# Next tile's xBC projection and conv interleaved with the current tile's SSD chunk

### What is the reference?

```python
def _token_mix(u, ...):
    proj = u @ w_in
    z, xbc, dt_raw, q, k, v = jnp.split(proj, [...], axis=-1)
    xbc = silu(conv1d_depthwise(xbc, conv_w, width=5) + conv_b)
    xs, bm, cm = jnp.split(xbc, [512, 768], axis=-1)
    dt = softplus(dt_raw + dt_bias)
    y_fwd = _ssd_chunked(xs, dt[:, :, 0], a[0], bm, cm, strict=False)
    y_bwd = flip(_ssd_chunked(flip(xs), flip(dt[:, :, 1]), a[1], flip(bm), flip(cm), strict=True))
    y = (y_fwd + y_bwd + xs * d_skip) * silu(z)
    q, k = rope(rms(q) * q_norm_w), rope(rms(k) * k_norm_w)
    y_attn = window_attention(q, k, v, sink_logit)
    return concat([rms(y) * ssd_norm_w, y_attn]) @ w_out
# _ssd_chunked, chunk 128: lmat = exp(masked cumulative sums); y_diag = (C B^T * lmat) xdt;
# states = B^T (decay * xdt); h = h * chunk_decay + states; y_off = C h * exp(cs)
# whole: ffn, token mix, ffn, each with a modulated RMS norm; 1024 wide, 8192 tokens, ffn 2816
```

### What was edited?

`xpre` and `xc` become pairs, one for each parity of the tile. The projection and conv of a tile become a list of 8 steps (projection of block cc + 1, conv of block cc). When an own tile that has a successor works its second chunk, the successor's steps are recorded between that chunk's operations: one ahead of the mask matmuls, one after each of the four mask Exps, one after the output matmuls, two after the state update. The successor then records none of its own. In such a chunk the convs use PSUM banks 6 and 7 together with the projections, the output matmuls use banks 0 and 1 instead of 6 and 7, and the z and q projection for the next chunk, which writes banks 0 and 1, is recorded after the output's sum on VectorE instead of before the mask matmuls. The far tiles and the first own tile record their steps as before.

```diff
         u2w = [WA.alloc([KC, 260], BF16) for _ in range(2)]
-        xpre = WA.alloc([8, 260], BF16)
-        xc = WA.alloc([8, 256], BF16)
+        xpres = [WA.alloc([8, 260], BF16) for _ in range(2)]
+        xcs = [WA.alloc([8, 256], BF16) for _ in range(2)]
         PB = 2
...
         own_next = {}
         _own = [(n_t_, tj_ * 2 + ci_, ci_) for n_t_, tj_ in enumerate(tile_order) if tj_ < NT2 // 2 for ci_ in (0, 1)]
         for a_, b_ in zip(_own[:-1], _own[1:]): own_next[a_[1]] = (b_[0], b_[2])
+        xbc_done = set()
+        zq_pending = [None]
+
+        def xbc_steps(n_t_, far_, shared_):
+            uw_ = u2w[n_t_ % 2]; uk_ = ("u2w", n_t_ % 2); par_ = n_t_ % 2
+            xc_ = xcs[par_]; xp_ = xpres[par_]
+            ncc_ = 6 if far_ else 8
+
+            def xproj(cc):
+                b = 6 + cc % 2
+                for kc in range(KC):
+                    mm(ps[b][:, 0:260], win[:, kc, 512 + cc * 128:512 + (cc + 1) * 128], uw_[:, kc, :], kc == 0, kc == KC - 1,
+                       ["win", uk_], [PSK(b)])
+                cp("dve" if far_ else "act", xp_[:, cc, :], ps[b][:, 0:260], [PSK(b)], [("xpre", par_, cc)])
+
+            def xconv(cc):
+                b = (6 if shared_ else 4) + cc % 2
+                for k in range(5):
+                    mm(ps[b][:, 0:256], DG[:, cc, k, :], xp_[:, cc, k:k + 256], k == 0, k == 4, ["DG", ("xpre", par_, cc)], [PSK(b)])
+                act(xc_[:, cc, :], ps[b][:, 0:256], AF.Silu, [PSK(b), "sm"], [("xc", par_, cc)], bias=sm[:, O_CB + cc:O_CB + cc + 1])
+
+            steps = []
+            for cc in range(ncc_):
+                def f(cc=cc):
+                    if cc == 0: xproj(0)
+                    if cc + 1 < ncc_: xproj(cc + 1)
+                    xconv(cc)
+                steps.append(f)
+            return steps
+
         load_u2w(tile_order[0], 0)
         for n_t, tj in enumerate(tile_order):
             far = tj >= NT2 // 2
             uw = u2w[n_t % 2]; uk = ("u2w", n_t % 2)
             if n_t + 1 < len(tile_order): load_u2w(tile_order[n_t + 1], n_t + 1)
-            ncc = 6 if far else 8
-
-            def xproj(cc):
-                b = 6 + cc % 2
-                for kc in range(KC):
-                    mm(ps[b][:, 0:260], win[:, kc, 512 + cc * 128:512 + (cc + 1) * 128], uw[:, kc, :], kc == 0, kc == KC - 1,
-                       ["win", uk], [PSK(b)])
-                cp("dve" if far else "act", xpre[:, cc, :], ps[b][:, 0:260], [PSK(b)], [("xpre", cc)])
-
-            def xconv(cc):
-                b = 4 + cc % 2
-                for k in range(5):
-                    mm(ps[b][:, 0:256], DG[:, cc, k, :], xpre[:, cc, k:k + 256], k == 0, k == 4, ["DG", ("xpre", cc)], [PSK(b)])
-                act(xc[:, cc, :], ps[b][:, 0:256], AF.Silu, [PSK(b), "sm"], [("xc", cc)], bias=sm[:, O_CB + cc:O_CB + cc + 1])
-
-            xproj(0)
-            for cc in range(ncc):
-                if cc + 1 < ncc: xproj(cc + 1)
-                xconv(cc)
-            XC = [("xc", i) for i in range(8)]
+            par = n_t % 2
+            xc = xcs[par]; xpre = xpres[par]
+            if n_t not in xbc_done:
+                for f in xbc_steps(n_t, far, False): f()
+            XC = [("xc", par, i) for i in range(8)]
+            xsteps = []
+            if (not far) and n_t + 1 < len(tile_order):
+                xsteps = xbc_steps(n_t + 1, False, True)
+                xbc_done.add(n_t + 1)
+
+            def xstep():
+                if ovl and xsteps: xsteps.pop(0)()
             for ci in ((1, 0) if far else (0, 1)):
                 c = tj * 2 + ci; pb = c % PB
                 own = not far; halo = (c == NH)
+                ovl = own and ci == 1 and len(xsteps) > 0
+                bY, bO = (0, 1) if ovl else (6, 7)
                 tc0 = ci * 128
                 ucols = slice(2 + tc0, 2 + tc0 + 128)
                 xcols = slice(tc0, tc0 + 128)
...
+                    tr(psb[3][:, i * 128:(i + 1) * 128], xc[:, i, xcols], ident_bf, [("xc", par, i)], [PSK(3)])
                 if own:
                     cp("act", qf[pb], ps[1][:, 0:512], [PSK(1)], [("qf", pb)])
                     act(szb[pb], ps[0][:, 0:512], AF.Silu, [PSK(0)], [("szb", pb)])
                     dma(SZ[c], szb[pb], [("szb", pb)], [("SZ", c)], ("szs", pb))
                     nxt = own_next.get(c)
-                    if nxt is not None: emit_zq(*nxt)
+                    if nxt is not None:
+                        if ovl: zq_pending[0] = nxt
+                        else: emit_zq(*nxt)
                 if own or halo:
                     cp("act", kfb[pb], ps[2][:, 0:128], [PSK(2)], [("kfb", pb)])
...
                     for g in range(2):
                         mm(ps[2][:, 256 + g * 128:256 + (g + 1) * 128], xc[:, 4 + g, xcols], xc[:, 6 + g, xcols], True, True, XC, [PSK(2)])
                     dma(CTS[c].rearrange("p (g l) -> p g l", l=128), xc[:, 6:8, xcols], XC, [("CTS", c)], "cts")
+                    xstep()
                     for mi, (dr, g, msk, rhsm, CBd) in enumerate(combos):
                         bS = 4 + mi % 2
                         for r in range(4):
                             mm(ps[bS][:, r * 128:(r + 1) * 128], lT[mi][:, r, :], rhsm, True, True, [("lT", mi)], [PSK(bS)])
                         act(exs[mi], ps[bS][:, 0:512], AF.Exp, [PSK(bS)], [("exs", mi)])
+                        xstep()
                         if mi == 1:
                             p2v = ps[2][:, 256:512].rearrange("p (g l) -> p g l", l=128)
                             tt("dve", CBf, p2v, bc(MKF, 1, 2), ALU.mult, [PSK(2)], ["CBf"])
...
                     for h in range(8):
                         g = h // 4; r = h % 4
                         hs = slice(h * 64, (h + 1) * 64)
-                        mm(ps[6][:, hs], MT[g][:, r, :], xdt_f[:, hs], True, False, [("MT", g), "xdt_f"], [PSK(6)])
-                        mm(ps[6][:, hs], MT[2 + g][:, r, :], xdt_b[:, hs], False, False, [("MT", 2 + g), "xdt_b"], [PSK(6)])
-                        mm(ps[6][:, hs], DI[:, h, :], xsB[:, hs], False, True, ["xsB"], [PSK(6)])
+                        mm(ps[bY][:, hs], MT[g][:, r, :], xdt_f[:, hs], True, False, [("MT", g), "xdt_f"], [PSK(bY)])
+                        mm(ps[bY][:, hs], MT[2 + g][:, r, :], xdt_b[:, hs], False, False, [("MT", 2 + g), "xdt_b"], [PSK(bY)])
+                        mm(ps[bY][:, hs], DI[:, h, :], xsB[:, hs], False, True, ["xsB"], [PSK(bY)])
                     for g in range(2):
-                        mm(ps[7][:, g * 256:(g + 1) * 256], xc[:, 6 + g, xcols], hfb[:, g * 256:(g + 1) * 256], True, True,
-                           XC + ["hfb"], [PSK(7)])
+                        mm(ps[bO][:, g * 256:(g + 1) * 256], xc[:, 6 + g, xcols], hfb[:, g * 256:(g + 1) * 256], True, True,
+                           XC + ["hfb"], [PSK(bO)])
+                    xstep()
                     tt("dve", xw_f.rearrange("p (h d) -> p h d", d=64), xs3, bc(wc[:, 0:8], 2, 64), ALU.mult, ["xsB", "WDT"], ["xw_f"])
                 tt("dve", xw_b.rearrange("p (h d) -> p h d", d=64), xs3, bc(wc[:, 8:16], 2, 64), ALU.mult, ["xsB", "WDT"], ["xw_b"])
                 if own:
-                    tt("dve", ytmp.rearrange("p (h d) -> p h d", d=64), ps[7][:, 0:512].rearrange("p (h d) -> p h d", d=64),
-                       bc(Ec[:, 0:8], 2, 64), ALU.mult, [PSK(7), "T3"], ["ytmp"])
-                    tt("dve", ypart[pb], ytmp, ps[6][:, 0:512], ALU.add, ["ytmp", PSK(6)], [("ypart", pb)])
+                    tt("dve", ytmp.rearrange("p (h d) -> p h d", d=64), ps[bO][:, 0:512].rearrange("p (h d) -> p h d", d=64),
+                       bc(Ec[:, 0:8], 2, 64), ALU.mult, [PSK(bO), "T3"], ["ytmp"])
+                    tt("dve", ypart[pb], ytmp, ps[bY][:, 0:512], ALU.add, ["ytmp", PSK(bY)], [("ypart", pb)])
+                    if zq_pending[0] is not None:
+                        emit_zq(*zq_pending[0]); zq_pending[0] = None
                     dma(YP[c], ypart[pb], [("ypart", pb)], [("YP", c)], ("yps", pb))
                 for (bH, xw, xwn) in (((2, xw_f, "xw_f"), (3, xw_b, "xw_b")) if own else ((3, xw_b, "xw_b"),)):
                     for g in range(2):
...
                     tt("dve", hb, htmp, ps[3][:, 0:512], ALU.add, ["htmp", PSK(3)], ["hb"])
                     if halo:
                         cp("act", hbb, hb, ["hb"], ["hbb"])
+                if own:
+                    xstep(); xstep()
+                    while ovl and xsteps: xsteps.pop(0)()
                 for (src, sk, sqb, ssb, nh, outb, nm) in branches:
                     s3 = src.rearrange("p (h d) -> p h d", d=64)
                     tt("dve", s3, s3, bc(ssb[:, 0:nh], 2, 64), ALU.mult, [sk, (nm + "ss", pb)], [sk])
```

More of the change, by code:

```diff
@@ L640, in build @@
                 for i in range(6):
-                    tr(psb[3][:, i * 128:(i + 1) * 128], xc[:, i, xcols], ident_bf, [("xc", i)], [PSK(3)])
+                    tr(psb[3][:, i * 128:(i + 1) * 128], xc[:, i, xcols], ident_bf, [("xc", par, i)], [PSK(3)])
```

### Where does the old version spend its time?

One profiled execution on the slowest core, in us unless ns is written; L12 is line 12 of the kernel. 1 busy time (PEld: TensorE's weight loads), 2 busy tenths in 40 slices (PEclk: granted clock), 3 DMA queues, 4 the chain that ended last, 5 costly groups with the idle time before them and its releaser, 6 DMA issues.

```text
span 5146.4 us, 63690 instructions; the slowest of 8 cores (5109.7 to 5146.4 us)
## 1 busy us (share of the span) xinstructions
PE 4009.1 (78%) x22002; PEld 1985.7 (39%) x22002; DVE 1935.0 (38%) x3526; ACT 1679.2 (33%) x2400; POOL 173.3 (3%) x166
## 2 busy tenths in 40 slices
PE   0068999999999999994676566655468988898899
PEld 0023444444444444442553344433223433343334
DVE  2023333333333333334335555555433333333331
ACT  2011222222222222211224444444444654465341
POOL 0100000000000000000000000000000000000000
PEclk9999999999999999996777777777679999999999
DMA  9996666666655566662111111111323454345434
GB/s 249 158 161 177 183 188 197 195 196 192 187 169 169 172 170 174 172 171 67 30 26 35 40 43 38 39 38 39 90 90 120 159 180 141 118 165 167 141 120 162
DMA packets 360903, 685.42 MB, mean 133 GB/s; under 512 B 101136, under 2 KB 199568, under 8 KB 360464
## 3 DMA queue, kind: packets, MB, share of 16 engines
q1 hardware_dynamic: 253600, 589.54, 36.7%
q0 software_dynamic: 106992, 91.82, 9.8%
HBM read 642.66 MB, written 119.46 MB: 148 GB/s over the span
## 4 chain that ended last, share of the span: by engine, by line
PE 63%; DMA 15%; DVE 11%; issue 5%; ACT 5%; SPq 0%; DVEq 0%; ACTq 0%; POOL 0%; POOLq 0%
PE ps L197 62%; DVE warena L210 8%; DMA warena<-wgb 6%; DMA wgb<-wg 3%; DMA wdb<-wd 3%; ACT warena L207 2%; DMA warena<-wdb 1%; ACT L207 1%; ACT warena L223 1%; DVE warena L216 1%; DMA wub<-wu 1%; PE ps L200 1%; DVE warena L228 1%; DVE warena L231 1%; DVEq L106 0%
## 5 line engine op out<-in xcount | busy, mean ns | idle before, releaser
L197 PE MATMUL ps<-warena 128*128 128x512 bf16 (+5 forms) x18664 | 3732.0, 360 | 505.5 <-DVE warena L210 158.7
L197 PEld LDWEIGHTS ps<-warena 128*128 128x128 bf16 x18664 | 1796.5, 102 | 2381.1 <-issue 763.6
L210 DVE TENSOR_TENSOR warena<-ps,warena 128x512 bf16<-128x512 f32 (+2 forms) x656 | 432.9, 664 | 1435.0 <-PE ps L197 1040.8
L207 ACT ACTIVATE warena<-ps 128x512 f32<-128x512 f32 (+1 forms) x880 | 509.9, 596 | 1051.5 <-PE ps L197 1026.4
L207 ACT ACT_TABLE_LOAD x402 | 515.8, 1283 | 715.0 <-PE ps L197 461.5
L210 DVE TENSOR_TENSOR warena<-warena 128x512 f32<-128x512 f32 (+5 forms) x968 | 580.0, 618 | 144.5 <-ACT warena L223 105.5
L207 ACT ACTIVATE warena<-warena 128x2 f32<-128x2 f32 (+6 forms) x279 | 228.2, 819 | 836.7 <-DVE warena L219 584.7
L219 DVE SCALAR_TENSOR_TENSOR warena<-ps,carena,warena 128x512 f32<-128x512 f32 x256 | 192.2, 751 | 674.7 <-PE ps L197 673.5
L223 ACT ACTIVATE warena<-ps 128x260 bf16<-128x260 f32 (+7 forms) x423 | 228.4, 564 | 250.7 <-PE ps L200 166.0
L200 PE MATMUL ps<-carena,warena 128*64 128x128 bf16 (+1 forms) x962 | 112.1, 270 | 244.5 <-DVE warena L210 218.5
L197 PE MATMUL ps<-carena,warena 128*128 128x1 bf16 (+3 forms) x1664 | 91.1, 188 | 254.6 <-DVE warena L225 157.6
(11 more groups left out here) (48 smaller groups left out, 569.6 us busy)
## 6 DMA issues: line engine op xcount, KB each, us to landing
warena<-wgb SPq DMA_DIRECT2D x264, 512.0 KB, 5.0
warena<-wub SPq DMA_DIRECT2D x264, 512.0 KB, 5.5
warena<-wdb SPq DMA_DIRECT2D x192, 704.0 KB, 5.1
warena<-w_ada SPq DMA_DIRECT2D x9, 4096.0 KB, 35.0
warena<-xT SPq DMA_DIRECT2D x16, 2048.0 KB, 14.9
X<-warena POOLq DMA_DIRECT2D x8, 2048.0 KB, 8.2
U<-warena POOLq DMA_DIRECT2D x16, 1024.0 KB, 13.9
warena<-X SPq DMA_DIRECT2D x8, 2048.0 KB, 12.6
```

Source lines behind the costliest of these rows:

```text
L197: P.op("pe", lambda e: e.matmul(out, lhsT, rhs, start=start, stop=stop), r, w)
L207: P.op("act", lambda e: e.activation(out=out, in_=in_, func=func, **kw), r, w)
L210: P.op(eng, lambda e: e.tensor_tensor(out=out, in0=in0, in1=in1, op=op), r, w)
```

### How fast was the old version?

| what | value |
|---|---|
| time, median of 3 runs | 5171.04 us (5159.89 to 5496.23) |
| profiled execution's own time | 5147.94 us |
| its span, slowest core | 5146.4 us |
| spans of the eight cores | 5109.7 to 5146.4 us |
| PE busy | 4009.1 us (78%) |
| DVE busy | 1935.0 us (38%) |
| ACT busy | 1679.2 us (33%) |
| ACT table loads | 402, 1283 ns each |
| granted TensorE clock, mean | 0.892 |

### Did it help?

Run time went up by 1.2%.

The changed kernel takes 1.0117 times the time of the one before, 95% interval 1.0062 to 1.0172: slower by a little over 1%, within the 2% on either side. The profiled execution took 5205.03 us with a span of 5203.5 us, beside 5147.94 and 5146.4 us before. (The medians over all executions, 5570.65 and 5214.26 us, hold executions in which the cores of a die had a lower clock than the rest; the ratio leaves those out.)

What follows compares the result with a forecast made beforehand. VectorE was taken to hold the chain in the chunks, with ScalarE paying in table loads: -12.9 + 10.3 + 3 + 2.5 + 2 - 1.3 = +3.6 us a tile, times 15 = +54 us; 5220 us, 8 in 10 between 5130 and 5290.

Steps and rivals of the forecast that it cites:

- Projection and conv off the chain, last steps in the tail, one load less at the next tile: Own tiles of the second stage: 12.9 us leave the chain, last two steps add about 2, one load less returns 1.3.
- Two loads, a Silu and a copy in each of three gaps between Exps: Second chunk's mask Exps on ScalarE: 1.28 x 2 + 0.47 + 0.39 = 3.4 us a gap, 10.3 us before the last mask product.
- About 1 us more a gap in handovers: Three gaps between the second chunk's mask Exps: handovers add about 1 us each, 3 us a tile.
- The first step, ahead of the first Exp: Second chunk, step recorded before the first mask Exp: costs about 2.5 us at the projection's pace.
- Moving the z and q projection is neutral: Its 4.4 us move from before the Exps to before the state matmuls, for which VectorE waits: no gain.
- The next tile's start: Start of the following own tile: one table load less returns 1.3 us; no other change there was counted.
- The strongest case against: Second chunk: VectorE fills Exp gaps with other products, clock rises from 0.57; about 6 us a tile kept, 5080 us.

### Why the prediction held, and which of its steps did not

The forecast was 5220 us, 1.0095 of the 5171 us before, from +3.6 us in each of 15 tiles; measured were a ratio of 1.0117 and +3.4 us in a tile. That the total is so close is partly luck: 2.9 us a tile that were priced in handovers did not come, and 2.9 us that the sum did not hold did, 1.3 for the first step with the moved projection and 1.6 at the start of the next tile.

**Main cause.** The kernel is slower because the change took 12.4 us per tile off the chain (the next tile's projection and conv, which used to run alone) and put 15.8 us back. The largest part, 10.4 us, is that the four mask Exps of a chunk, 1.7 us apart before from first to fourth, now take 12.1 us, as each waits on ScalarE for a copy, a table load, a conv Silu and a second load. That ScalarE holds this stretch is shown: with 7 of 8 projection and 4 of 5 conv matmuls of each interleaved block left out it still took 11.92 us. About half is the loads themselves: with Exp in place of Silu in those convs it fell to 6.95 us, and the part of the kernel that the change touches (first to last store of silu(z)) from 998 to 1002 us to 944 us, where it was 947 before the change. What tips the balance could equally be the place of the z and q projection: with that projection recorded behind the state matmuls and the last steps, and all loads still there, the kernel took 0.992 (0.9877 to 0.9962) of the one before.

**Projection and conv off the chain, last steps in the tail, one load less at the next tile: -12.2 us predicted.** Right; the stretch from the state's copy to the next tile's silu(z) shrank from 20.22 to 7.85 us, -12.4.

**Two loads, a Silu and a copy in each of three gaps between Exps, 10.3 us.** Right: two loads of 1.28 us, one Silu and one copy, 3.98 us from Exp to Exp less the 0.58 us of the Exp before. The Trainium skill ("ScalarE: Activation LUTs", What ACT_TABLE_LOAD costs) states about 1283 ns for the load and 1380 ns of drain besides for every switch. The trace agrees on the load and shows no such drain: a load begins 0.02 us after the Silu and the Exp 0.02 us after the load.

**About 1 us more a gap in handovers, 3 us.** Wrong, and this is the first failed step: handovers cost 0.1 us over all three gaps (10.4 measured against 10.3), since TensorE had its step done while ScalarE loaded tables, and waited 2.15 us for it rather than the reverse. That holds while the step is fast: with the z and q projection put back ahead of the mask matmuls, one gap took 4.96 us instead of 3.98, where a step's 13 matmuls took 2.96 us instead of 1.60.

**The first step, ahead of the first Exp, 2.5 us at the projection's pace.** Wrong, a mis-sized term on the other side: from silu(z) to the first Exp the chunk took 7.45 us where 6.74 less the 4.4 of the moved projection would leave 2.3, so the step cost 5.1 us. It was priced at the pace of the projection before, where the clock was 0.88, but this stretch had a granted 0.67: the step's 23 matmuls, two small ones among them, took 4.43 us, and 2.62 us with the z and q projection behind the last steps, where the clock was 0.95. The price was right for the other order: with the z and q projection put back ahead of the step, the way to the first Exp was 9.27 us, 2.5 more than before, at clock 0.90.

**Moving the z and q projection is neutral, 4.4 us off and 4.4 on.** Right as to the sum, wrong in its sizes. With the projection put back in its old place, the changed part took 998.4 us beside 998 to 1002. Against that kernel the move took only 1.8 us off the way to the first Exp, 0.8 between the Exps and 0.5 at the next tile's start, and put 3.3 us on between the fourth Exp and the state's copy, where VectorE waits 3.49 us for the state matmuls behind it. What the step hid is that a third place was far better: recorded behind the state matmuls and the last steps, the projection saved 3.3 us of VectorE's wait, 1.6 us at the start of the next chunk, which it then leads into at clock 1.00 instead of 0.78, and 1.8 us ahead of the first mask Exp of the chunk after.

**The next tile's start, put at nothing but one load less.** Wrong, a cost that the sum left out: from silu(z) to the first Exp the next tile's first chunk took 7.65 us instead of 6.06, at clock 0.78 instead of 1.00. The moved projection is not the reason, for with it put back the stretch took 8.13 us at clock 0.74. What the rows show ahead of it is a less busy TensorE: before, it was busy 15.88 of 20.22 us, and now 3.81 of 7.85. Where it was busy 6.89 of 8.07 us, with the z and q projection behind the last steps, the stretch took 6.06 us at clock 1.00 again.

**The strongest case against, VectorE using the gaps and the clock rising, 5080 us.** It did not come: VectorE was busy 2.07 of the 12.09 us between the Exps. The clock did rise, to 0.82 between the Exps and 0.90 behind them, from the 0.57 of the second chunk's later part before, but the first of these stretches is held by ScalarE, and in the second VectorE waits for the z and q projection.

Open: how much of the 5.2 us that stay between the Exps without loads is matmuls and how much the shared PSUM bank; no run gave the steps banks of their own. Open too is what set the clock of the first step: 0.67 and 0.95 followed first chunks that look alike (TensorE busy 7.68 and 7.71 of 18.08 us, clock 0.57 and 0.54), and with both edits together (the late z and q projection, and Exp in place of the conv Silu) both kinds of first step, 5.51 and 7.5 to 7.8 us to the first Exp, occur on one core. So the 1.8 us are measured and their cause is not shown. Also open is why cores of one execution differed by up to 34.5 us in the changed part when the four steps were grouped behind the Exps.

### What carries over to other kernels?

Before filling an engine's idle time, list what the filler asks of the other engines at that spot. Here the matmuls fit, but each brought an activation of another table set between two Exps, 3.4 us a time. And a large filler goes behind the small operations that another engine waits for: moving the 16 matmuls of the z and q projection by a few lines took the kernel from 1.0117 to 0.992 of the one before, while leaving out most matmuls of the interleaved steps took it only to 1.0036.

### What did the runs show of the hardware?

- Fewer matmuls can leave the rest slower. With the 13 matmuls of each interleaved step cut to 2, the clock between the mask Exps fell from 0.82 (TensorE busy 6.23 of 12.09 us) to 0.50 (3.20 of 11.92), the z and q projection behind it ran almost wholly at the lower level, and of some 66 us that were expected (4.4 in each of 15 tiles) about 15 came. The 13 matmuls of a step took 1.60 us at the higher level (2.4 GHz) and 2.96 us at the lower (1.2 GHz). The Trainium skill ("TensorE: Matmul & The Clock Gate", What's actually happening) says that "the default state is throttled, and activity releases the throttle"; these rows agree.
- A table switch cost 1.32 us on ScalarE, the load of 1.28 and 0.02 on either side (Silu ends at 2952.45 us, the load begins at 2952.47, the Exp at 2953.77), also with six loads in the 12.1 us between the first and the fourth mask Exp.
